# Chunks of 512 tokens 520 columns apart, and split-weight rows of 1040 columns

## The edit

The pitch of chunks with 512 tokens becomes 520 columns (2080 bytes) in both tiles of dense inputs; those with 528 tokens and the 256 tokens of the memory stay as they were. The two rows of each buffer of split weights become 1040 columns long (4160 bytes) of which 1024 are used. Every access to a chunk takes the new pitch. No instruction is added or taken away, and no count of elements changes.

```diff
--- before.py
+++ after.py
@@ -57,6 +57,10 @@
 BLOCK1_ARENA = 12 * T1 + 5 * BANK + 8 * P
 
 STAGING, PARTS, TEMPS = 3, 3, 16
+
+
+PITCH = {T1: T1, T2: T2 + 8, MEM: MEM}
+PART = DC * P + 16
 
 
 MASKED = float(2.0 ** 100)
@@ -455,11 +459,11 @@
         return ap[tuple(at)]
 
     def act_chunk(self, k, width):
-        base = k * width
+        base = k * PITCH[width]
         return (self.m["act"][:, 0, base:base + width], self.m["act"][:, 1, base:base + width])
 
     def hid_chunk(self, k, width):
-        base = k * width
+        base = k * PITCH[width]
         return (self.m["hid"][:, 0, base:base + width], self.m["hid"][:, 1, base:base + width])
 
     def mixed1(self, k, width):
@@ -490,7 +494,7 @@
 
     def cross(self, half, h, i):
 
-        both = self.m["act"][:, half, 2 * h * T2:(2 * h + 2) * T2].rearrange("p (c t) -> p c t", c=2)
+        both = self.m["act"][:, half, 2 * h * PITCH[T2]:(2 * h + 2) * PITCH[T2]].rearrange("p (c t) -> p c t", c=2)
         return both[:, :, i * P:(i + 1) * P]
 
     def staged(self, n):
@@ -654,7 +658,7 @@
             bank = K.bank[banks[i]][:, 0:cols]
             for kk in range(2):
                 k = 2 * p + kk
-                here = slice(k * width + i * P, k * width + (i + 1) * P)
+                here = slice(k * PITCH[width] + i * P, k * PITCH[width] + (i + 1) * P)
                 for c in ((k,) if (i + 1) * P <= width else (k, k + 1)):
                     if c < DC:
                         w.wait_ge(*K.hi_there(stage, l, c))
@@ -688,7 +692,7 @@
             k, wk = 2 * p + kk, slice(kk * cols, (kk + 1) * cols)
             w.wait_ge(*K.hi_there("in2", l, k))
             for i in range(4):
-                here = slice(k * T2 + i * P, k * T2 + (i + 1) * P)
+                here = slice(k * PITCH[T2] + i * P, k * PITCH[T2] + (i + 1) * P)
                 e.matmul(K.bank[4 + i][:, 0:cols], act[:, 0, here], w_hi[:, wk], start=k == 0, stop=False)
                 w.wait_ge(*K.done("lo", n))
                 e.matmul(K.bank[4 + i][:, 0:cols], act[:, 0, here], w_lo[:, wk], start=False, stop=False)
@@ -2631,7 +2635,7 @@
             iw=sb("index_weights", [4, IDX_HEADS]),
             temps=[sb(f"temp{n}", [T1]) for n in range(TEMPS)],
             staging=[sb(f"weights_float32_{n}", [DC * P]) for n in range(STAGING)],
-            parts=[sb(f"weights_hi_lo_{n}", [2, DC * P], F32R) for n in range(PARTS)],
+            parts=[sb(f"weights_hi_lo_{n}", [2, PART], F32R) for n in range(PARTS)],
             psum=[ctx.enter_context(nc.psum_tensor(f"psum{n}", [P, 2 * BANK], F32)) for n in range(4)],
         )
         tally = Tally()
```

## The program it belongs to

```python
# first block, for each layer (528 tokens, D_MODEL = 1024)
proj = rms_norm(h, norm_mix_g[l]) @ w_in[l]            # attention and recurrent branches
h = h + concatenate([o_attn, o_rec], axis=-1) @ w_out[l]
g, u = split(rms_norm(h, norm_ffn_g[l]) @ w_gu[l], [D_FF])   # D_FF = 2816
h = h + (silu(g) * u) @ w_down[l]
# second block, for each layer (512 tokens)
x = layer_norm(ALPHA * x + hybrid_mixer(x, ...), ...)   # w_in, w_mix_out
x = layer_norm(ALPHA * x + memory_cross_attention(x, mem, w_q, w_kv, w_o), ...)
x = layer_norm(ALPHA * x + square(relu(x @ w_ff1)) @ w_ff2, ...)   # 4096 wide
```

## The kernel as it stood

| | |
|---|---|
| median of 3 runs | 2923.17 us |
| profiled execution, span | 2920.5 us |
| PE busy | 2815.6 us (96%), 15782 matmuls |
| PEld busy (weight loads, beside PE) | 2358.1 us (81%) |
| DVE, ACT, POOL busy | 57%, 43%, 14% |
| chain that ended last | PE 83%, DVE 11%, ACT 2%, issue 2% |
| lines L569, L572, L575 in that chain | 23% each |
| granted TensorE clock | 9 or more tenths of full speed in each of 40 slices |
| DMA | 244.36 MB, mean 84 GB/s |

### Its profile

The page is one execution under the profiler, slowest core; times in us unless marked ns, Lnnn a source line. Parts: engine busy times, 40 slices in busy tenths (PEclk is TensorE's granted clock), DMA queues, the critical chain, the costliest instruction groups (busy, mean ns, idle before and its releaser), DMA issues.

```text
span 2920.5 us, 39185 instructions
## 1 busy us (share of the span) xinstructions
PE 2815.6 (96%) x15782; PEld 2358.1 (81%) x15782; DVE 1660.5 (57%) x2517; ACT 1264.6 (43%) x2157; POOL 421.2 (14%) x337
## 2 busy tenths in 40 slices
PE   8999999999989999999999999999999999999997
PEld 7878999998877788887668878888776688788886
DVE  6776645454786744446976465333658754663335
ACT  5574322234674422224554544333445545453333
POOL 2221000001221000001343110000313431200003
PEclk9999999999999999999999999999999999999999
DMA  4112232232112323332123213332221232133232
GB/s 145 48 45 66 87 95 89 93 95 80 44 44 69 101 94 95 99 92 83 59 80 113 75 65 102 94 96 94 82 83 51 76 112 87 65 94 95 93 99 68
DMA packets 71923, 244.36 MB, mean 84 GB/s; under 512 B 9152, under 2 KB 10816, under 8 KB 71744
## 3 DMA queue, kind: packets, MB, share of 16 engines
q1 hardware_dynamic: 66528, 235.50, 25.0%
q10 hardware_dynamic: 5216, 6.36, 0.7%
HBM read 239.73 MB, written 2.10 MB: 83 GB/s over the span
## 4 chain that ended last, share of the span: by engine, by line
PE 83%; DVE 11%; ACT 2%; issue 2%; POOL 1%; DMA 0%; SPq 0%; ACTq 0%; DVEq 0%
PE psum L569 23%; PE psum L572 23%; PE psum L575 23%; PE psum L638 2%; DVE temp L2157 2%; DVE small L2155 1%; DVE weights_hi_lo L1718 1%; PE psum L664 1%; PE psum L670 1%; PE psum L666 1%; PE psum L1060 1%; PE psum L1072 1%; PE psum L757 1%; PE psum L899 1%; DVE small L2128 1%
## 5 line engine op out<-in xcount | busy, mean ns | idle before, releaser
L569 PE MATMUL psum<-act_hi_lo,weights_hi_lo 128*128 128x264 f32 (+2 forms) x2544 | 777.9, 345 | 3.5 <-ACT temp L1262 2.8
L572 PE MATMUL psum<-act_hi_lo,weights_hi_lo 128*128 128x264 f32 (+2 forms) x2544 | 756.5, 336 | 1.9 <-DVE weights_hi_lo L1718 1.9
L575 PE MATMUL psum<-act_hi_lo,weights_hi_lo 128*128 128x264 f32 (+2 forms) x2544 | 756.1, 336 | 0.0
L1155 ACT ACTIVATE weights_hi_lo<-weights_float 128x1024 fp32r<-128x1024 f32 (+2 forms) x446 | 463.7, 1042 | 525.3 <-PE psum L575 456.4
L1718 DVE TENSOR_TENSOR weights_hi_lo<-weights_float,weights_hi_lo 128x1024 fp32r<-128x1024 f32 (+2 forms) x446 | 555.5, 1246 | 222.7 <-ACT weights_hi_lo L1155 221.2
L569 PE MATMUL psum<-hidden_hi_lo,weights_hi_lo 128*128 128x512 f32 (+2 forms) x1584 | 521.7, 359 | 7.8 <-ACT arena L1498 4.8
L575 PE MATMUL psum<-hidden_hi_lo,weights_hi_lo 128*128 128x512 f32 (+2 forms) x1584 | 513.1, 354 | 2.3 <-POOL hidden_hi_lo L1981 2.2
L572 PE MATMUL psum<-hidden_hi_lo,weights_hi_lo 128*128 128x512 f32 (+2 forms) x1584 | 512.6, 353 | 0.0
L569 PEld LDWEIGHTS psum<-act_hi_lo,weights_hi_lo 128*128 128x128 f32 x2544 | 440.2, 189 | 75.1 <-issue 17.7
L572 PEld LDWEIGHTS psum<-act_hi_lo,weights_hi_lo 128*128 128x128 f32 x2544 | 438.7, 189 | 52.0 <-issue 2.6
L575 PEld LDWEIGHTS psum<-act_hi_lo,weights_hi_lo 128*128 128x128 f32 x2544 | 438.0, 188 | 52.1
(11 more groups left out here) (277 smaller groups left out, 3320.2 us busy)
## 6 DMA issues: line engine op xcount, KB each, us to landing
weights_float<-in_w_ff SPq DMA_DIRECT2D x128, 512.0 KB, 3.5
weights_float<-in_w_gu SPq DMA_DIRECT2D x88, 512.0 KB, 3.6
weights_float<-in_w_in SPq DMA_DIRECT2D x70, 512.0 KB, 3.6
weights_float<-in_w_down SPq DMA_DIRECT2D x32, 448.0 KB, 3.3
weights_float<-in_w_out SPq DMA_DIRECT2D x16, 512.0 KB, 3.6
weights_float<-in_w_down SPq DMA_DIRECT2D x16, 512.0 KB, 3.5
weights_float<-in_w_mv SPq DMA_DIRECT2D x16, 512.0 KB, 3.2
weights_float<-in_w_mix SPq DMA_DIRECT2D x16, 512.0 KB, 3.3
```

The source lines that it names most:

```text
L569: e.matmul(slot[:, place:place + c1 - c0], w_hi[:, col], x_hi[:, c0:c1], start=first, stop=False)
L572: e.matmul(slot[:, place:place + c1 - c0], w_lo[:, col], x_hi[:, c0:c1], start=False, stop=False)
L575: mm = e.matmul(slot[:, place:place + c1 - c0], w_hi[:, col], x_lo[:, c0:c1], start=False, stop=final)
L1155: e.activation(K.parts(n)[0][:, 0:cols], K.staged(n)[:, 0:cols], ACT.Copy).then_inc(*K.did("hi", n))
```

## A guess before measuring

TensorE's matmul spacing was taken to bound the touched parts; act_hi_lo's 3600 matmuls saving 5.3 ns each gave 19 us, with a little more off (29.6 us at most), hence 2902 us, range 2890 to 2923.

## Measured

New time over old: 1.0053, so slower.

The kernel with the change takes 2938.98 us (median of 4 runs, 2937.48 to 2939.33), the kernel before beside it 2922.82 us: ratio 1.0053, 95% interval 1.0039 to 1.0068. It is 16.2 us slower. The forecast was 2902 us, about 21 us faster than before.

A forecast was written before the change was run, and what follows sets the result against it.

The forecast's parts named there:

- What bounds the kernel: In the parts touched, TensorE is busy 96% of the span; only spacing of matmul starts matters, no copy or wait added.
- The place of the operands as the cause: Dense 512-column matmuls: 232.0 ns out of act_hi_lo, 226.7 out of hidden_hi_lo, differing only by where the tile lies.
- what a varied place brings: Varied places bring 512-column excess near 11.8 ns, 29.6 us saved at most; likeliest act_hi_lo falls to 226.7 ns, 19 us.
- The yardstick of 264 columns: In the 528-column stage chunk places shift by 64 bytes; matmuls take 121.8 ns, 11.8 over, taken as guide for 512 columns.
- The way to the other side: Tile bases or odd chunks' 32-byte offsets set spacings: hidden_hi_lo falls to 232.0 ns, 16 us more, 2939 us; slower 0.08.

## Review

### Why the prediction was wrong

**What bounds the kernel: right.** The prediction said that TensorE's distance from one matmul to the next sets the time, and that no wait or copy is added. PE's busy time grew by 17.9 us and the span by 17.0 us, idle time before the dense groups did not change, and the difference of the distances (4.7 ns on 3024 matmuls, 0.6 ns on 3600) gives 16.4 us beside the 16.2 measured. That this closes so well is partly luck: in the profiled executions a lower granted clock cost 3.4 us more after than before, and other matmuls gave about 2 us back.

**The place of the operands as the cause: right, and shown.** The prediction read two spacings for one shape, 232.0 ns out of act_hi_lo and 226.7 ns out of hidden_hi_lo, and held the tiles' places for the cause. With act_hi_lo moved to the place of hidden_hi_lo modulo 256 bytes and no other tile moved against that grid, both ran at 226.7 ns and the kernel took 2909.9 us and not 2922.1. It called both spacings constant from chunk to chunk; only the fast one is (226 or 227 ns each), while the starts behind 232.0 ns lie 230 to 236 ns apart. The Trainium skill's page "TensorE: Matmul & The Clock Gate", section "Step-by-step: what each phase is for", says that loading the next tile's weights does not take read bandwidth from the running matmul. In these traces a weight load does overlap the running matmul, but the distance between matmuls went from 226.7 to 232.0 ns when only the place of the weights changed, so the two are not independent here; whether it is read bandwidth that is lost, no run shows.

**The step that failed: what a varied place brings.** The prediction took 232.0 ns as the penalty of one bad place. It expected that varying places would bring all matmuls near the excess of 11.8 ns over pure streaming that those of 264 columns show, or at least bring act_hi_lo down to 226.7 ns and leave hidden_hi_lo there, 19 us less. It is the other way round. 226.7 ns is the special case, and 231.7 to 233.3 ns on average is what every other placement measured gives: one tile 128 bytes off, rows at 128 and 64, or chunks and slices spread over all multiples of 32. The main cause of the loss is that the change spread the places of hidden_hi_lo's chunks and of the weight slices, which had all stood at the same place modulo 256 bytes, so that its 3024 matmuls of 512 columns went from 227.6 to 232.3 ns (14.2 us). act_hi_lo had nothing to lose (231.9 to 232.5 ns, 2.2 us). With the 520-column pitch alone the kernel took 2939.4 us, with the 1040-column weight rows alone 2934.0, beside 2922.1 for the kernel before: either half is enough, because one displaced operand breaks the relation, and so the halves do not add.

**The yardstick of 264 columns: wrong.** The prediction took the excess of matmuls whose place varies, 11.8 ns at 264 columns, as what varied places would give at 512. Measured at 512 columns with varied places: 232.3 ns, an excess of 19.0. A shorter matmul was no guide. In the kernel that put both tiles at the best place, matmuls of 264 columns out of act_hi_lo even went from 121.4 to 122.1 ns and those of 256 columns from 117.2 to 119.9, while those of 512 went from 231.9 to 227.5. Why the shorter ones go the other way is open.

**The way to the other side: right in time, half right in cause.** The prediction also priced the opposite outcome: hidden_hi_lo goes to 232.0 ns with act_hi_lo staying, 2939 us. Measured were 232.3 ns and 2938.98 us. That the time agrees to the microsecond is partly luck, as hidden_hi_lo's matmuls cost 14.2 us and not 16, and act_hi_lo's added 2.2. It put that down to the tiles' bases or to the 32-byte offsets of odd chunks. Offsets of the chunks are not needed for it: with all chunks in place and only the weights' rows lengthened, hidden_hi_lo ran at 232.0 ns. What had to be asked is what the fast tile had in common with its other operand: hidden_hi_lo starts at byte 51968 and the weights at byte 203264, both multiples of 256, while act_hi_lo starts at 17280, which is not. The places could be worked out from the sizes of the tiles before any run.

### What to carry to other kernels

When matmuls of 512 columns like these run at two spacings in one trace, look at the places of both operands, the streamed one and the stationary one, before changing either; the faster of the two spacings is the state to keep. Here padding for "less regular" addresses destroyed the only good relation, and 512 bytes spent to bring the slower tile to the faster one's place (384 ahead of it, 64 on each of its two rows) gave 12.2 us. That is the net of 15.8 us from the matmuls of 512 columns and 3.6 us lost on those of 264 and 256, so a kernel of shorter matmuls need not gain. Padding of a row or a pitch moves every tile and buffer behind it too, so its effect is judged by the resulting places and not by the tile that was padded.

### What the runs showed of the hardware

- float32r matmuls of 512 columns that each load their own 128 x 128 weights follow each other at 226.7 ns (544 cycles at 2.4 GHz) when chunk and slices stand at equal places modulo 256 bytes, and at 231.7 to 233.3 ns on average otherwise. Where they alternate with attention's matmuls, equal places gave no 226.7 ns (231.5 between 1650 and 1700 us of the kernel before). Equal was tested at 0 against 0 and at 128 against 128, and with places 256 bytes apart (hidden_hi_lo at 256 modulo 512, the weights at 0); 128 bytes apart, either way round, gave 233.3 ns.
- Matmuls of 256 columns go the other way: 119.9 ns in both kernels in which act_hi_lo and the weights stand at equal places, 117.2 with rows at 128 and 64 against 0, 118.8 with both rows at 128 against 0.
- It seems to be a property of the sequence and not of the single pair: in the trace with the change, 375 matmuls whose chunk and next slice both happened to stand at 0 modulo 256, between others that did not, took 233.6 ns on average.
- In the traces the distances follow the places and repeat: single starts of the kernel with the change lie 225 to 255 ns apart, in a pattern that comes back every three pieces of weights, the number of buffers.
- Open: what makes the 256 bytes (distances of 64 bytes were measured only mixed with others), whether a pitch that moves chunk and slice by the same step would keep the short spacing, and why matmuls of 264 columns, which never run at equal places here from chunk to chunk, gain nothing from a better base.
